# Entry into Gate between the embedding's tiles, squares in PSUM banks, and roots, sums and bank openings moved, in a three-layer block kernel

## The edit

- The entry into Gate runs while the embedding's later tiles are multiplied: VectorE gives back the first four banks, then the others between the steps of `stage_after`; ScalarE copies embedding tiles between its own steps, and its loads come afterwards.
- `spread` and `memory` open each bank just before its first matmul instead of all four at the start.
- In most norms ScalarE writes its squares to two PSUM banks (`sqbanks`) instead of the scratch tile `sq`.
- The table for the root is brought in ahead of the squares instead of just ahead of the root.
- Several sums of squares and spreads of roots stand at later places among the matmuls.
- In the second layer's mixer, the subtraction for `lalo` comes after the masking of `at_`, and a half of the values is taken ahead of `memory_shares`.

```diff
...
     sqbank = [ptp, sq[:, 0, :]]
+    sqbanks = [ptp, pv]
     og_bank = [[ebank[i % 2 * 2 + hd // 2][:, hd % 2 * GDV:(hd % 2 + 1) * GDV] for hd in range(GH)] for i in range(TT)]
...
                 arrivals = {k: xs + k + 1 for k in range(KD)}
-            for m in range(WIDE):
-                open_tile(t + m)
             for turn, k in enumerate(order):
...
                 for m in range(WIDE):
+                    if turn == 0:
+                        open_tile(t + m)
                     piece = turn * WIDE + m
...
             _, m_hi, m_lo = mem[layer]
-            for i in range(4):
-                open_tile(t + i)
             for k in range(KD):
...
                 for i in range(2):
+                    if first:
+                        open_tile(t + i)
                     w = slice(c + i * P, c + (i + 1) * P)
...
                 for i in range(2):
+                    if first:
+                        open_tile(t + 2 + i)
                     a = slice(i * P, (i + 1) * P)
...
             squares, roots = lambda: sum_features(KD), lambda: spread_roots(rstd)
-            spread(xhi, xlo, between={4: squares, 5: roots} if squared else None)
+            spread(xhi, xlo, between={4: squares, 7: roots} if squared else None)
             xs += KD
...
         stationary_loop(xhi, xlo, 2)
-        stationary(xhi, xlo, KD, 2, between={(0, 2): lambda: sum_features(3), (0, 4): lambda: spread_roots(rstd2),
-                                             (1, 2): lambda: sum_features(2), (1, 4): lambda: spread_roots(rstd3)})
+        stationary(xhi, xlo, KD, 2, between={(0, 2): lambda: sum_features(3), (0, 6): lambda: spread_roots(rstd2),
+                                             (1, 2): lambda: sum_features(2), (1, 6): lambda: spread_roots(rstd3)})
         stationary_loop(xhi, xlo, 3)
...
         stationary(yhi, ylo, KC_, KD)
-        stationary(xhi, xlo, KD, KD, fresh=KD, between={(2, 2): lambda: sum_features(KD, MEM // P, True),
-                                                        (2, 5): lambda: spread_roots(rstd_m, MEM // P)})
+        stationary(xhi, xlo, KD, KD, fresh=KD, between={(3, 0): lambda: sum_features(KD, MEM // P, True),
+                                                        (3, 3): lambda: spread_roots(rstd_m, MEM // P)})
         xs += KD
...
         xs += 2
-        stationary(p_hi, p_lo, 2, KD, between={(1, 0): lambda: sum_features(KD), (2, 0): lambda: spread_roots(rstd)})
+        stationary(p_hi, p_lo, 2, KD, between={(3, 0): lambda: sum_features(KD), (4, 0): lambda: spread_roots(rstd)})
         mark["ple"] = t
...
                 if k:
-                    add_square(k == 1)
-            add_square(False)
+                    add_square(k == 1, of=sqbanks)
+            add_square(False, of=sqbanks)
...
                 if k:
-                    add_square(k == 1)
+                    add_square(k == 1, of=sqbanks)
             lows(gain, 0, 3)
             residual(KD - 1)
-            add_square(False)
+            add_square(False, of=sqbanks)
             lows(gain, 3, 5)
-            add_square(False)
+            add_square(False, of=sqbanks)
             lows(gain, 5, KD)
...
                     add_square(k == 2, of=sqbank)
-                if k == 1 and meanwhile:
-                    meanwhile()
+                if meanwhile and k in meanwhile:
+                    meanwhile[k]()
             if squares:
...
                 if k:
-                    add_square(k == 1)
-            add_square(False)
+                    add_square(k == 1, of=sqbanks)
+            add_square(False, of=sqbanks)
...
         gather_down(y_o)
-        stage_after(y_o, "mix_post", "ffn_pre", meanwhile=lambda: memory_out(0))
+        stage_after(y_o, "mix_post", "ffn_pre", meanwhile={1: lambda: memory_out(0)})
         feed_forward("ffn0")
...
         invert(rstd)
-        for k in range(KD):
-            dve.wait_ge(sem["e_copied"], k + 1)
-            n.tell(sem["acc_free"])
+
+        def embedded(first, last):
+
+            for k in range(first, last):
+                dve.wait_ge(sem["e_copied"], k + 1)
+                n.tell(sem["acc_free"])
+
+        embedded(0, 4)
+        stage_after(y_d, "ffn_post", None, squares=False, inverted=True,
+                    meanwhile={1: lambda: embedded(4, 6), 2: lambda: embedded(6, 7), 3: lambda: embedded(7, KD)})
         t_add(KD)
-        stage_after(y_d, "ffn_post", None, squares=False, inverted=True)
         for k in range(KD):
...
         add_square(False)
-        stage_after(e, "ple_post", "nmix0", meanwhile=lambda: memory_out(1))
+        stage_after(e, "ple_post", "nmix0", meanwhile={1: lambda: memory_out(1)})
...
             give(V.scalar_tensor_tensor(mq1[:, i, :], take(), -MDH ** -0.5, rstd[:, :], ALU.mult, ALU.mult))
-        dve.wait_ge(sem["lah_ready"], 1)
-        n.did(V.tensor_tensor(lalo[:, :, :].rearrange(flat), la[:, :, :].rearrange(flat),
-                              plain(lahi[:, :, :]).rearrange(flat), ALU.subtract), sem["la_ready"], False)
         halves = 0
...
             give(V.tensor_tensor(tiled(at_[:, hd, :]), tiled(take()), mk[:, 0:1, :].to_broadcast([P, TT, P]), ALU.mult))
+
+        dve.wait_ge(sem["lah_ready"], 1)
+        n.did(V.tensor_tensor(lalo[:, :, :].rearrange(flat), la[:, :, :].rearrange(flat),
+                              plain(lahi[:, :, :]).rearrange(flat), ALU.subtract), sem["la_ready"], False)
...
                 memory_lowest(pair, half)
+                if (pair, half) != (1, 1):
+                    take_half()
                 if half:
                     memory_shares(pair)
-                if (pair, half) != (1, 1):
-                    take_half()
         for pair in range(2):
...
             if k:
-                add_square(k == 1)
-        add_square(False)
+                add_square(k == 1, of=sqbanks)
+        add_square(False, of=sqbanks)
         invert(rstd)
...
-        def highs(gain, then_square=True):
+        def highs(gain, then_square=True, after={}):
...
                     square(h[:, k, :], sqbank)
+                if k in after:
+                    after[k]()
...
-        def squares(tiles, arrived=None):
+        def squares(tiles, to=None):
             nonlocal src
             for i, what in enumerate(tiles):
-                if arrived:
-                    arrived(i)
-                else:
-                    act.wait_ge(sem["src_ready"], src + 1)
-                    src += 1
-                square(what)
+                act.wait_ge(sem["src_ready"], src + 1)
+                src += 1
+                square(what, to)
...
             nonlocal bc
-            warm(ACT.Sqrt)
             act.wait_ge(sem["bc_ready"], bc + 1)
...
         act.wait_ge(sem["in_col"], 16)
+        warm(ACT.Sqrt)
         for k in range(KD):
...
             n.did(A.activation(sinr[part, :], cs[QK:P, :], ACT.Copy), sem["act_step"], False)
+        warm(ACT.Sqrt)
         squares([lat[:, k, :] for k in range(3)])
...
             n.did(A.activation(xhi[:, i, :], acc[:, (mark["mix"] + i) % 4, :], ACT.Copy), sem["mh_ready"])
+        warm(ACT.Sqrt)
         for k in range(KD):
...
         root(rstd_m, D, MEM // P, rstd_mt[:, :])
-        squares(tiles(y_o))
+        warm(ACT.Sqrt)
+        squares(tiles(y_o), sqbanks)
         root(rstd, D)
+        warm(ACT.Sqrt)
         highs("ffn_pre")
...
         load(p_f[:, :, :], p_t, "in_p")
-        squares(tiles(y_d))
+        warm(ACT.Sqrt)
+        squares(tiles(y_d), sqbanks)
         act.wait_ge(sem["acc_ready"], mark["down0"])
         load(mem[1][0][:, :, :], mem_t, "in_mem1")
+
+        def embedded(first, last):
+            for k in range(first, last):
+                tile = mark["down0"] + k
+                act.wait_ge(sem["acc_ready"], tile + 1)
+                n.did(A.activation(e[:, k, :], acc[:, tile % 4, :], ACT.Copy), sem["e_copied"], False)
+
+        embedded(0, 3)
+        root(rstd, D)
+        embedded(3, 5)
+        highs(None, False, {0: lambda: embedded(5, 7), 1: lambda: embedded(7, KD)})
         load(dmf[:, :, :], sums, "in_sums")
...
             load(wg[g * QUAD:g * QUAD + GR, :], wgate, "in_wg")
-        warm(ACT.Sqrt)
-        for k in range(KD):
-            if k == 1:
-                root(rstd, D)
-            tile = mark["down0"] + k
-            act.wait_ge(sem["acc_ready"], tile + 1)
-            n.did(A.activation(e[:, k, :], acc[:, tile % 4, :], ACT.Copy), sem["e_copied"], False)
-        highs(None, False)
         warm(ACT.Sigmoid)
...
                 memory_ahead(1, k)
+            if k == KD:
+                warm(ACT.Sqrt)
             if k:
...
         root(rstd, D)
+        warm(ACT.Sqrt)
         highs("nmix0")
...
         def entry(gain):
-            squares(tiles(h, KD - 1))
+            warm(ACT.Sqrt)
+            squares(tiles(h, KD - 1), sqbanks)
             ahead(gain, 0, 4)
-            squares([h[:, KD - 1, :]])
+            squares([h[:, KD - 1, :]], sqbanks)
```

(6 more changed lines are left out.)

## The computation

```python
def rmsnorm(x, g):
    xf = x.astype(jnp.float32)
    return (xf * lax.rsqrt(jnp.mean(xf * xf, axis=-1, keepdims=True) + EPS) * g).astype(x.dtype)

# first block, after its mixer
h = h + rmsnorm(mixed @ w_o, g_mix_post)
f = (gelu(gate) * val) @ w_ffn_down            # gate, val: convolved halves of rmsnorm(h, g_ffn_pre) @ w_ffn_up
h = h + rmsnorm(f, g_ffn_post)
e = p @ w_ple_proj                             # the embedding
g = sigmoid(h @ w_ple_gate)                    # Gate
h = h + rmsnorm(e * g, g_ple_post)

# each of two further layers: the memory's keys and values, a mixer, a feed-forward
xn = rmsnorm(h, norm_mix[i])
mem_kv = rmsnorm(mem, norm_mem[i]) @ w_mem_kv[i]
h = h + concat(mixer(xn), mem_attention(xn, mem_kv)) @ w_out[i]
h = h + conv_ffn(rmsnorm(h, norm_ffn[i]))
# and at the end
return rmsnorm(h, final_norm)
```

## Where the time went without the edit

| | |
|---|---|
| time, median of 3 runs (lowest to highest) | 2169.63 us (2169.54 to 2171.61) |
| the profiled execution: time, span | 2168.88 us, 2166.7 us |
| mean granted clock of TensorE, share of full speed | 0.989 |
| TensorE matmul busy | 2087.6 us (96%) |
| VectorE busy | 1039.2 us (48%) |
| ScalarE busy | 586.9 us (27%) |
| GpSimd busy | 1283.5 us (59%) |

### Its profile

One profiled execution on the slowest core, in us unless ns is written; L12 is line 12 of the kernel. 1 busy time (PEld: TensorE's weight loads), 2 busy tenths in 40 slices (PEclk: granted clock), 3 DMA queues, 4 the chain that ended last, 5 costly groups with the idle time before them and its releaser, 6 DMA issues. The chain is left out here.

```text
span 2166.7 us, 30462 instructions
## 1 busy us (share of the span) xinstructions
PE 2087.6 (96%) x10310; PEld 1684.4 (78%) x10310; DVE 1039.2 (48%) x1762; ACT 586.9 (27%) x1170; POOL 1283.5 (59%) x835
## 2 busy tenths in 40 slices
PE   7999999999999988999899999999989999999997
PEld 6878767788888777799788888888864477888886
DVE  4452464755550157556555555335346636555312
ACT  3111333422220144222432222000226714222100
POOL 6666537666667646432466666767565556666673
PEclk9999999999999999999999999999999999999999
DMA  5223363333333423211123323332420022323332
GB/s 176 92 88 97 92 101 105 97 97 97 97 107 107 133 83 98 63 50 55 33 95 97 97 97 97 106 106 90 146 78 2 1 69 88 97 97 97 97 107 77
DMA packets 55365, 195.25 MB, mean 90 GB/s; under 512 B 5971, under 2 KB 6163, under 8 KB 55028
## 3 DMA queue, kind: packets, MB, share of 16 engines
q1 hardware_dynamic: 50544, 181.95, 26.5%
q10 hardware_dynamic: 4740, 12.20, 2.7%
HBM read 188.10 MB, written 6.03 MB: 90 GB/s over the span
## 5 line engine op out<-in xcount | busy, mean ns | idle before, releaser
L712 POOL TENSOR_TENSOR wlo<-wraw,whi 128x1024 fp32r<-128x1024 f32 x339 | 829.3, 2446 | 28.3
L710 POOL TENSOR_SCALAR whi<-wraw 128x1024 fp32r<-128x1024 f32 x339 | 360.4, 1063 | 724.6 <-PE acc L783 648.9
L783 PE MATMUL acc<-xhi,whi 128*128 128x512 f32 x1784 | 701.3, 393 | 28.4 <-POOL wlo L712 11.6
L787 PE MATMUL acc<-xlo,whi 128*128 128x512 f32 x1784 | 696.7, 391 | 0.0
L786 PE MATMUL acc<-xhi,wlo 128*128 128x512 f32 x1784 | 696.7, 391 | 0.0
L783 PEld LDWEIGHTS acc<-xhi,whi 128*128 128x128 f32 x1784 | 336.5, 189 | 107.9 <-issue 25.2
L787 PEld LDWEIGHTS acc<-xlo,whi 128*128 128x128 f32 x1784 | 336.3, 189 | 70.6
L786 PEld LDWEIGHTS acc<-xhi,wlo 128*128 128x128 f32 x1784 | 336.5, 189 | 68.8
L783 PE MATMUL acc<-fhi,whi 128*128 128x512 f32 x528 | 205.4, 389 | 0.0
L786 PE MATMUL acc<-fhi,wlo 128*128 128x512 f32 x528 | 205.4, 389 | 0.0
L787 PE MATMUL acc<-flo,whi 128*128 128x512 f32 x528 | 205.4, 389 | 0.0
(11 more groups left out here) (381 smaller groups left out, 2470.9 us busy)
## 6 DMA issues: line engine op xcount, KB each, us to landing
wraw<-in_weights SPq DMA_DIRECT2D x339, 512.0 KB, 3.5
distances<-vr ACTq DMA_DIRECT2D x1, 3840.0 KB
toep<-distances ACTq DMA_DIRECT2D x4, 768.0 KB, 6.5
h<-in_x_t SPq DMA_DIRECT2D x4, 512.0 KB, 9.6
mem<-in_mem_t ACTq DMA_DIRECT2D x2, 1024.0 KB, 15.0
out_t<-h SPq DMA_DIRECT2D x8, 256.0 KB, 2.0
dmf<-in_sums ACTq DMA_DIRECT2D x1, 576.0 KB, 9.9
p_f<-in_p_t ACTq DMA_DIRECT2D x1, 512.0 KB, 3.5
```

The source lines that it names most:

```text
L710: nc.gpsimd.tensor_scalar(whi[:, j, :], wraw[:, j % RAW, :], 1.0, 1.0, ALU.mult, ALU.mult).then_inc(sem["w_hi"], 1)
L712: nc.gpsimd.tensor_tensor(wlo[:, j, :], wraw[:, j % RAW, :], plain(whi[:, j, :]), ALU.subtract).then_inc(sem["w_split"], 1)
L783: m = nc.tensor.matmul(o, a_hi, b_hi, start=start, stop=False)
L787: m = nc.tensor.matmul(o, a_hi, b_lo, start=False, stop=stop)
```

## On the chip

Run time went down by 1.6%.

The kernel after takes 2136.14 us (median of 4, 2134.17 to 2137.66) against 2169.74 us before (2169.54 to 2171.61): ratio 0.9843, 95% interval 0.9826 to 0.9860. That is 33.6 us less, where 22 were forecast and the range of the forecast, 2138 to 2158 us, reached to 31.6.

The account below looks back on a forecast made before the run. TensorE was taken to bound the kernel, busy 2087.6 of 2166.7 us, so only 79 us of waits could be won back. Terms 12 + 2 + 3 + 2 + 1.5 + 2, some 22 us, gave 2147 us, range 2138 to 2158.

Parts of the forecast that it names:

- matmuls that ran slowly behind those waits: At Gate's entry: matmuls slowed behind the three waits there, counted as 2 us of the 12 us.
- The way into Gate: Between embedding and Gate: nearly all of 10.4 us of TensorE waits won back, plus 2 us for slow matmuls: 12 us.
- the first wait: In the embedding's tiles: TensorE's 3.5 us wait for the sum of squares, put down to ScalarE's loads and 1.28 us table.
- Why Gate's pass doesn't overtake the entry: Gate's first pass: VectorE's entry step takes 2.1 us, TensorE's tile about 2.7 us (12 matmuls), so TensorE should not overtake.
- The mixer's two moves: Second layer's mixer: half before the shares saves 2 of 3.0 us waiting for `vg`; the moved subtraction about 1.5.
- Squares in banks: Norms: adding a square takes 0.69 us from a bank against median 1.06; counts where a sum ends a stage, about 2 us.
- Roots: Outside the way into Gate: later placing should save 3 of the remaining 5.0 us of waits for roots.
- banks opened one by one: In `spread` and `memory`: opening banks one by one should save 2 us.
- The way to end slower: Gate's first pass stalls at each late-returned embedding bank, outgrowing the 12 us: about 2176 us; slower by over 0.2%: chance 0.03.

## Review

### Why the prediction fell short

The forecast named the right places and the right direction, and was too small: 22 us where 33.6 were measured. The main cause of the outcome is that the entry into Gate runs while the embedding's tiles are multiplied, with its sum, root and table placed so that TensorE doesn't wait for them. With that part alone put back to what it was, the kernel took 2153.68 us instead of 2136.14, so it carries about 17.5 of the 33.6 us. How much of it each of its parts carries (the later sum and root, the loads behind, the earlier entry) was not tried.

- **The step that failed: what the clock gives back.** The forecast counted waits as idle time, added 2 us at Gate for "matmuls that ran slowly behind those waits", and nothing elsewhere. In the profiled executions, 34.7 us apart, the same 10310 matmuls took 9.6 us less of TensorE's time, and its idle time fell by 25.1 us, where the forecast had about 20. So of the 12.7 us that it lacked there, 7.6 are clock and 5.1 idle time. Behind the waits on the way into Gate, the kernel before ran at a granted clock of 0.51 from 755 to 765 us and 0.58 from 775 to 779 us; after the change the stretch from 745 to 800 us runs at 1.00. That this is the clock and not only the waits was shown by filling the three waits of the kernel before with matmuls whose products nobody reads: the clock stayed at 1.00, and the stretch from the last copy of the down product to Gate's last product went from 72.5 to 68.7 us, though the root came no earlier. The Trainium skill gives the price of a throttled stretch as its time times the share of the clock that is missing (TensorE: Matmul & The Clock Gate, Terms), which is half of it here; the run agrees only for the part of a half-clock stretch in which TensorE had work and no later wait took up the gain: 3.8 us, where half of 13.6 would be 6.8.
- **The way into Gate, forecast 12 us: 15.6 us in the traces.** Its three waits (3.5, 2.4 and 4.5 us) went completely, as forecast; 3.8 us of the rest is what filling the waits showed for the clock. The remaining 1.4 us (15.6 - 10.4 - 3.8) weren't separated.
- **Why the first wait arose was read wrong.** The forecast put the first two waits down to ScalarE, which issues loads and then brings in the root's table. That holds for the root. The sum of squares waited for VectorE: its last two adds from the scratch tile took until 754.09 us, and the sum started at 754.19. With the way into Gate put back but the squares left in banks, the wait for the sum was 1.2 us and the wait for the root 5.4, 6.6 us together against 5.9 before: banks alone did not shorten them.
- **Why Gate's pass doesn't overtake the entry** was argued with a wrong number. `spread` works on three tiles, so a step is 9 matmuls, about 2.05 us, and not 12 and 2.7 us: no longer than the entry's 2.1 us. It is the head start that holds: the entry's first step starts at 751.49 us, Gate's first matmul at 756.78, and no wait of TensorE is left between 745 and 800 us.
- **The mixer's two moves, forecast 3.5 us: 4.8 us of waits.** With them alone put back the kernel took 2142.68 us, 6.5 more, and in the trace the waits of 3.0 and 1.8 us returned. The traces of before and after differ by 8.0 us at this place; the other 3 us are two stretches at half the clock in the kernel before, which did not come back with the waits.
- **Squares in banks, forecast 2 us**: with them alone put back into the scratch tile the kernel took 2140.06 us, 3.9 more by the medians, with intervals that overlap, and TensorE waited 2.0 us for a sum in the first block and 0.8 for the one ahead of Gate. The gain isn't at the last sum, whose wait is 2.5 us before and after: there an add took 0.69 us from the scratch tile as well.
- **Roots forecast 3 us, banks opened one by one 2 us**: the waits for roots outside Gate fell from 5.0 to 1.5 us, and the waits for `e`, `mv` and `y_o` from 4.4 to 0.4 us. Of the latter 4.0 us a part is no gain: at the norm behind Gate, where `e` and half of `mv` stood, the waits add up to 5.4 us before and 5.5 after, as the sum there is now waited for 1.9 us. The later place of the memory's sum, whose wait of 1.4 us had no term of its own, comes with 3.2 us in the traces. None of these was tried alone.
- **The way to end slower**, banks given back from inside VectorE's entry so that Gate's pass stalls at each, did not come: TensorE is busy 54.92 of 55.00 us there.

What stays open is which waits are followed by a drop of the clock. In the kernel before, waits of 1.8 and 3.0 us in the mixer were, and with the same waits put back in the kernel after they were not. So part of the 7.6 us was not to be known from a list of waits alone.

### What to carry to other kernels

Where TensorE is busy nearly throughout, as here with 96%, list its waits and read the granted clock behind each one in a window of its own: a wait can cost its idle time and again a part of that in slow matmuls, and both went when the waits into Gate went. Start the next stage's entry while a short stage still multiplies, and put sums and roots as late among the matmuls as their readers allow, with table and loads out of the way. Then look for the waits that the moves make: here a new one of 1.9 us appeared at the sum behind Gate, where the squares still go to the scratch tile. To tell clock from waiting, fill a wait with matmuls that nobody reads: what the time then falls by was clock.

### What the runs showed of the hardware

Matmuls that compute nothing of use made the kernel faster: with 42 of them in three waits it took 2167.33 us against 2170.20 (ratio 0.9989, interval 0.9979 to 0.9999), as the granted clock stayed at 1.00 where it had been at about half. Drops stood behind short waits too: in the kernel before the clock was at 0.50 right behind waits of 1.8 and 3.0 us, for 3.4 us each. It is no fixed price: with those two waits back in another kernel the clock stayed at 1.00, and four executions of that one program differed by 6.4 us (2138.13 to 2144.55) along with their mean granted clock (0.994 to 0.991).

VectorE's add of 128x512 float32 values took 0.69 us from a PSUM bank, and from the scratch tile in SBUF 0.69 us where GpSimd was idle (11 of 58 in the kernel before) and up to 2.91 us beside GpSimd's work.
